# Column halves for the sums of squares ahead of the MLPs, and ScalarE's gains in the second layer's mixer update

### What does this kernel compute?

```python
def rmsnorm(x, g):
    y = x * lax.rsqrt(jnp.mean(x * x, axis=-1, keepdims=True) + EPS)
    return y * g

for l in range(2):
    mix = hybrid_mixer(rmsnorm(h, norm_mix_pre[l]), ...)
    h = h + rmsnorm(mix, norm_mix_post[l])
    ff = squared_relu_mlp(rmsnorm(h, norm_mlp_pre[l]), w_mlp_up[l], w_mlp_down[l])
    h = h + rmsnorm(ff, norm_mlp_post[l])
return h[:, N_META:]
```

### Which lines change?

Ahead of the MLPs (`norm == PRE_MLP`), a piece's two tiles of squares are multiplied by 64 columns of the ones each, into the lower and the upper 64 rows of the bank, in place of two products with all 128 columns into all rows. A block's bank then holds two half sums, each repeated on 64 rows. ScalarE copies it into `acc`, TensorE multiplies `acc` by all the ones into the same bank, and the logarithm divides by 64 times as much. In the second layer's mixer update, ScalarE multiplies the mixer's output by the norm's gains ahead of VectorE, which then adds the old `h` in one instruction for both tiles.

```diff
+                if norm == PRE_MLP:
+                    for half in range(2):
+                        rows = slice(64 * half, 64 * half + 64)
+                        ins = nc.tensor.matmul(sum_bank(l, norm, b)[rows], ones[:, rows], sq(t, n)[:, half, :], start=first, stop=last,
+                                               skip_group_check=True)
+                    ins.then_inc(halves_done if last else sq_read, 1)
+                    return
                 nc.tensor.matmul(sum_bank(l, norm, b), ones[:, :], sq(t, n)[:, 0, :], start=first, stop=False)
...
+            def whole_sum(l, norm, b):
+                pe.wait_ge(halves_copied, halves_before(l, norm, b) + 1)
+                nc.tensor.matmul(sum_bank(l, norm, b), ones[:, :], acc[:, of_norm(l, norm).cols(b)], start=True, stop=True).then_inc(sum_done, 1)
...
+                    if norm == PRE_MLP and n % QT == (2 if t is FULL else 1) and n > QT:
+                        whole_sum(l, norm, n // QT - 1)
                 for k in range(QT, KT):
                     hi_passes(1, t.nb - 1, k)
+                if norm == PRE_MLP:
+                    whole_sum(l, norm, t.nb - 1)
                 for k in range(QT, KT):
                     ins = lo_pass(1, t.nb - 1, k)
...
             def log_mean(l, norm, b):
+                repeated = 64 if norm == PRE_MLP else 1
...
+            def copy_halves(l, norm, b):
+                act.wait_ge(halves_done, halves_before(l, norm, b) + 1)
+                nc.scalar.activation(acc[:, of_norm(l, norm).cols(b)], sum_bank(l, norm, b), ACT.Copy).then_inc(halves_copied, 1)
...
             def last_sum(l, norm):
+                if norm == PRE_MLP:
+                    copy_halves(l, norm, of_norm(l, norm).nb - 1)
...
+                def out_times_gain(b, us):
+                    for u in us:
+                        y, m = Y[:, KT - late + u, t.cols(b)], KT - late + u
+                        act.wait_ge(sq_y, total(squares, l, phase) + whole(l, phase) + b * late + u + 1)
+                        nc.scalar.activation(y, y, ACT.Copy, scale=par[:, l, P_GMIXPOST + m:P_GMIXPOST + m + 1]).then_inc(out_gained, 1)
...
                     new_piece(2)
+                    out_times_gain(1, range(late))
                     root(norm, 1)
                     new_piece(3)
                     new_piece(4)
-                    log_mean(l, norm + 1, 0)
+                    copy_halves(l, norm + 1, 0)
                     new_piece(5)
                     new_piece(6)
+                    log_mean(l, norm + 1, 0)
+                    new_piece(7)
                     inv_root(l, norm + 1, 0)
-                    new_piece(7)
...
+                    if t is LAST:
+                        ins = V.tensor_tensor(y, y, old, ALU.add)
-                    for k in range(2):
+                    for k in range(0 if t is LAST else 2):
                         ins = V.scalar_tensor_tensor(out=y[:, k], in0=y[:, k], scalar=par[:, l, gain + m + k:gain + m + k + 1],
                                                      in1=old[:, k], op0=ALU.mult, op1=ALU.add)
```

More of the change, by code:

```diff
@@ L456, in stream, with halves_before @@
             return dram[m:m + 2, :, t.first + b * t.bn:t.first + (b + 1) * t.bn].rearrange("k p n -> p k n")
+        def halves_before(l, norm, b):
+            return NB * l + b
         def sum_bank(l, norm, b):
@@ L476, in trunk_kernel @@
         sum_done, sum_read = sem("sum_done"), sem("sum_read")
+        halves_done, halves_copied = sem("halves_done"), sem("halves_copied")
         rs_ready = sem("rs_ready")
@@ L498, in trunk_kernel @@
         y_scaled, y_new, y_gained = sem("y_scaled"), sem("y_new"), sem("y_gained")
+        out_gained = sem("out_gained")
         h_stored = sem("h_stored")
@@ L1404, in log_mean @@
             def log_mean(l, norm, b):
+                repeated = 64 if norm == PRE_MLP else 1
                 act.wait_ge(sum_done, sum_index(l, norm, b) + 1)
-                nc.scalar.activation(rs[:, of_norm(l, norm).cols(b)], sum_bank(l, norm, b), ACT.Ln, scale=1.0 / D, bias=eps[:, 0:1])\
+                nc.scalar.activation(rs[:, of_norm(l, norm).cols(b)], sum_bank(l, norm, b), ACT.Ln, scale=1.0 / (D * repeated), bias=eps[:, 0:1])\
                     .then_inc(sum_read, 1)
+            def copy_halves(l, norm, b):
+                act.wait_ge(halves_done, halves_before(l, norm, b) + 1)
+                nc.scalar.activation(acc[:, of_norm(l, norm).cols(b)], sum_bank(l, norm, b), ACT.Copy).then_inc(halves_copied, 1)
             def inv_root(l, norm, b):
@@ L1506, in update @@
                     squares_of(0, range(late))
+                    if t is LAST:
+                        out_times_gain(0, range(late))
                 if last:
@@ L1550, in update @@
                     root(norm, 2)
[L1551 to L1559, removed]
+                    if phase == 0:
+                        new_piece(5)
+                        new_piece(6)
+                        copy_halves(l, norm + 1, 0)
+                        new_piece(7)
+                        new_piece(8)
+                        log_mean(l, norm + 1, 0)
+                        new_piece(9)
+                        new_piece(10)
+                        copy_halves(l, norm + 1, 1)
+                        inv_root(l, norm + 1, 0)
+                        new_piece(NX - 1)
+                        log_mean(l, norm + 1, 1)
+                        inv_root(l, norm + 1, 1)
+                    else:
+                        new_piece(5)
+                        new_piece(6)
+                        log_mean(l, norm + 1, 0)
+                        for n in range(7, NX - 1):
+                            new_piece(n)
+                        log_mean(l, norm + 1, 1)
+                        inv_root(l, norm + 1, 0)
+                        inv_root(l, norm + 1, 1)
+                        new_piece(NX - 1)
             for n in range(2):
@@ L1733, in _, with tile_times_gain @@
                     load_old(n, h_out[l - 1] if l > 0 else x_in, out)
+                def tile_times_gain(m):
+                    y = Y[:, m, out.all()]
+                    act.wait_ge(sq_y, total(squares, l, 0) + m + 1)
+                    nc.scalar.activation(y, y, ACT.Copy, scale=par[:, l, P_GMIXPOST + m:P_GMIXPOST + m + 1]).then_inc(out_gained, 1)
                 for m in range(whole(l, 0)):
                     square_out(l, m, J_O + m, 0)
+                    if l == L - 1 and m >= 1:
+                        tile_times_gain(m - 1)
+                if l == L - 1:
+                    tile_times_gain(whole(l, 0) - 1)
                 update(l, 0, h_out[l - 1] if l > 0 else x_in, h_mid[l])
@@ L2008, in block_out, with when_gained @@
                 ins.then_inc(block_free if b < t.nb - 1 else ps_free[j % 2], 1)
+            def when_gained(l, n):
+                m, b = piece(n)
+                late = m + 1 - whole(l, 0)
+                dve.wait_ge(out_gained, m + 2 if late < 0 else whole(l, 0) + b * LATE[l][0] + late + 1)
             def add_halves(n):
@@ L2049, in new_piece @@
                         dve.wait_ge(y_gained, b * late + m + 2)
+                    if t is LAST:
+                        when_gained(l, n)
                     V.tensor_tensor(y, y, rs[:, c].unsqueeze(1).to_broadcast([128, 2, t.bn]), ALU.mult).then_inc(y_scaled, 1)
```

### What does the profiler show before the change?

One profiled execution on the slowest core, in us unless ns is written; L12 is line 12 of the kernel. 1 busy time (PEld: TensorE's weight loads), 2 busy tenths in 40 slices (PEclk: granted clock), 3 DMA queues, 4 the chain that ended last, 5 costly groups with the idle time before them and its releaser, 6 DMA issues.

```text
span 2209.4 us, 34577 instructions
## 1 busy us (share of the span) xinstructions
PE 2186.9 (99%) x13888; PEld 1990.1 (90%) x13888; DVE 1640.6 (74%) x1649; ACT 899.8 (41%) x1053; POOL 342.9 (16%) x195
## 2 busy tenths in 40 slices
PE   8999999999999999999999999999999999999998
PEld 7999989999999999999989999887788888888888
DVE  7788635576878877979687886354768779779897
ACT  4564424352433433333354653242524433433435
POOL 3333215112000000000313322151130000000000
PEclk9999999999999999999999999999999999999999
DMA  4111102255653654554341111022556544643744
GB/s 145 41 54 32 37 20 96 73 180 191 252 183 138 221 187 160 194 202 172 110 142 42 53 39 39 20 96 69 179 208 231 190 182 168 237 171 127 253 152 153
DMA packets 126928, 300.49 MB, mean 136 GB/s; under 512 B 9840, under 2 KB 29552, under 8 KB 126832
## 3 DMA queue, kind: packets, MB, share of 16 engines
q1 hardware_dynamic: 59568, 172.58, 21.9%
q10 hardware_dynamic: 67264, 126.55, 16.7%
HBM read 265.24 MB, written 33.85 MB: 135 GB/s over the span
## 4 chain that ended last, share of the span: by engine, by line
PE 87%; DVE 8%; ACT 2%; issue 2%; DMA 0%; POOL 0%; SPq 0%; DVEq 0%; ACTq 0%; POOLq 0%
PE banks L808 26%; PE banks L1142 23%; PE banks L1179 22%; PE banks L978 5%; PE banks L865 3%; DVE lr L2205 1%; PE banks L870 1%; PE banks L1279 1%; PE banks L853 1%; PE banks L852 1%; PE banks L1286 1%; PE banks L1256 1%; PE banks L1235 1%; PE banks L1294 1%; DVE xc L2234 1%
## 5 line engine op out<-in xcount | busy, mean ns | idle before, releaser
L808 PE MATMUL banks<-X,w_hl 128*128 128x348 f32 (+3 forms) x3264 | 556.9, 329 | 0.0
L808 PEld LDWEIGHTS banks<-X,w_hl 128*128 128x128 f32 x3264 | 522.8, 188 | 17.1 <-issue 3.0
L1142 PE MATMUL banks<-X,w_hl 128*128 128x260 f32 (+1 forms) x2268 | 363.4, 320 | 0.0
L1142 PEld LDWEIGHTS banks<-X,w_hl 128*128 128x128 f32 x2268 | 323.9, 188 | 34.1 <-DVE Y L2468 0.4
L1179 PE MATMUL banks<-sum_hi,w_hl 128*128 128x260 f32 (+1 forms) x1440 | 310.5, 320 | 0.0
L708 POOL TENSOR_SCALAR w_hl<-w_raw 128x1024 fp32r<-128x1024 f32 x59 | 69.5, 1178 | 1155.8 <-PE banks L1142 515.7
L1179 PEld LDWEIGHTS banks<-sum_hi,w_hl 128*128 128x128 f32 x1440 | 223.6, 188 | 21.1
L1179 PE MATMUL banks<-sum_lo,w_hl 128*128 128x260 f32 (+1 forms) x720 | 191.1, 320 | 0.0
L712 POOL TENSOR_TENSOR w_hl<-w_raw,w_hl 128x1024 fp32r<-128x1024 f32 x59 | 174.6, 2959 | 4.9
L1795 ACT ACTIVATE sum_hi<-hid 128x1040 fp32r<-128x1040 f32 (+1 forms) x72 | 76.8, 1066 | 200.1 <-PE banks L1179 200.1
L2537 DVE TENSOR_TENSOR Y<-banks,Y 128x520 f32<-128x520 f32 (+1 forms) x144 | 122.5, 872 | 21.6 <-PE banks L1179 20.8
(11 more groups left out here) (271 smaller groups left out, 3706.9 us busy)
## 6 DMA issues: line engine op xcount, KB each, us to landing
w_raw<-w_units SPq DMA_DIRECT2D x142, 512.0 KB, 3.5
r<-w_units SPq DMA_DIRECT2D x88, 512.0 KB, 4.0
X<-t_mem ACTq DMA_DIRECT2D x52, 520.0 KB, 5.5
X<-t_mem ACTq DMA_DIRECT2D x52, 512.0 KB, 5.4
X<-t_mem SPq DMA_DIRECT2D x32, 520.0 KB, 5.6
X<-t_mem SPq DMA_DIRECT2D x32, 512.0 KB, 5.8
t_extra<-t_mem ACTq DMA_DIRECT2D x19, 520.0 KB, 4.4
t_extra<-t_mem ACTq DMA_DIRECT2D x19, 512.0 KB, 5.3
```

The source lines that it names most:

```text
L808: ins = nc.tensor.matmul(out[:, b, lead:t.width(b)], wp, xp[:, b * t.bn + lead:b * t.bn + t.width(b)], start=first and n == 0, stop=last a ...
L1142: ins = nc.tensor.matmul(banks[:, first + b, 0:t.block], wp, xp[:, b * t.block:(b + 1) * t.block], start=opens and (half, kk, i) == (0, 0, ...
```

### What were the times without the change?

| what | value |
|---|---|
| time, median of 3 runs | 2210.37 us (2210.19 to 2212.29) |
| the profiled execution: time, span | 2211.12 us, 2209.4 us |
| TensorE products: busy, share | 2186.9 us, 99% |
| VectorE: busy, share | 1640.6 us, 74% |
| ScalarE: busy, share | 899.8 us, 41% |
| chain that ended last | PE 87%, DVE 8%, ACT 2% |

### What did the forecast say?

TensorE, busy 99% of the span, was taken to bound both stages; -4.0 - 2.8 + 3.4 + 4 = +0.6 us, less about 2 us for overlap, gave about -1.4 us: 2209.0 us, between 2203.0 and 2215.0.

### Did it help?

The edit hardly moved the run time (+0.14%).

| | before | after |
|---|---|---|
| time, median of 22 runs | 2211.91 us (2210.19 to 2213.57) | 2214.85 us (2211.94 to 2216.69) |
| ratio, 95% interval | | 1.0014 [1.0008, 1.0020] |
| the profiled execution: time, span | 2211.12, 2209.4 us | 2212.42, 2210.5 us |

The profiled execution of the changed kernel is one of the shorter ones: its span is only 1.1 us longer than before.

The account below looks back on a forecast made before the run.

Parts of the forecast that it names:

- Two parallel halves save time, less a change of shape: MLP column sums: a 512-column piece costs 1.2 us for 1.7 (4 us saved), a 348-column one 0.93 for 1.16 (2.8).
- The whole sums, and a wait of about 2 us a layer: Whole sums cost 1.7 + 1.7 us; TensorE idles about 2 us per layer before the third product, 4 in all.
- worse than its length: Last whole sum, behind twelve product passes: logarithm starts about 3.5 us after the last half sum, delaying the third product.
- The sum: Both layers' stages: -4.0 - 2.8 + 3.4 + 4 = +0.6 us, less about 2 us, about -1.4 us.
- since VectorE's shorter pieces and the waits partly overlap: Reason given for taking about 2 us off the +0.6 us total, giving about -1.4 us.
- the case that had been given the highest chance: Whole kernel's time within 0.2% of before, chance 0.50; faster by over 0.2% had 0.28, slower 0.22.
- ScalarE's gains fall into its idle time: Multiplying by gains fits ScalarE's idle time and takes only about 0.2 us a piece from VectorE.
- The strongest way to the other side: Changes of the array's shape cost 0.5 us a piece and the final wait stands in full, giving 2216 us.

### Why was the prediction wrong?

**The main cause.** The change replaces each block's sums by half sums, a copy by ScalarE and a whole sum on TensorE. For the last block that whole sum is queued behind twelve product passes, eight of which have not begun when the copy is done. The norm's factor is what VectorE needs to free the first set of output banks, so the MLP's third product waits 1.9 us for that set in each layer, where it had not waited. Up to the third products TensorE gets through 2.95 us sooner than before; the two waits take 3.77 us, and some 2 us more are lost behind them. With the last block alone summed as before the change, both waits were gone and the kernel took 2210.32 us, beside 2214.85 for the whole change and 2211.47 for the kernel before on the same chip.

**Two parallel halves save time, less a change of shape: right, in size too.** The prediction gave 0.5 us for a piece of 512 columns and 0.23 for one of 348, with 0.35 us lost around each group where the array changes shape. Measured: 0.52 (3.98 us a piece for 4.50), and 0.24 (from one piece's start to the next 2.85 us for 3.09).

**The whole sums, and a wait of about 2 us a layer: right.** The waits are 1.90 and 1.87 us, and in the second layer the logarithm starts 3.9 us after the last half sum (1574.14 for 1570.27), where about 3.5 had been forecast (before the change it is 0.04 us; the prediction had read 0.2). The term that the prediction called "worse than its length" is the one that decides.

**The sum: +0.6 us by its own terms, and wrong from there on.** These were 6.8 us saved on the pieces, against 3.4 for the whole sums and 4 for the two waits. The prediction then took "about 2 us" off "since VectorE's shorter pieces and the waits partly overlap", for which it had no row. There is no such overlap: the waits stand in full, and the two stretches, each from the first pass of the MLP's first products to the first pass of its third, are together 0.82 us longer than before (38.76 and 36.97 us for 37.93 and 36.98). Left at +0.6 the sum would have been right for the stretches within 0.3 us, in part by luck: the net saving is 2.95 us for 3.4, the waits are 3.77 for 4, and the two misses cancel in part. The subtraction is the step that failed, and it turned the sign: 2.9 us slower in place of 1.4 us faster. The time still lies inside the stated range, up to 2215.0 us, and within 0.2% of before, the case that had been given the highest chance.

**What a wait costs: missed.** The prediction priced a wait at its length. The measured loss is 2.9 us, and the stretches hold 0.8 of it. In the kernel before with nothing but such a wait added, by four copies on ScalarE that serve nothing, the stretches grew by 3.7 us and the median by 5.9. Part of the difference is TensorE's clock: in a second trace of the changed kernel it is granted at half for 3.4 us behind each of the two waits, and that execution is 4.0 us longer than before, 0.8 us in the stretches and 3.1 in the two parts of the kernel that follow the waits. In the first trace of the changed kernel there is no such fall, and the span is 1.1 us longer. The mean granted clock of whole executions points the same way. It is 0.997 in 11 of the changed kernel's 33 executions, in 2 of 11 with ScalarE's gains taken back, and in 2 of 8 of the kernel before with the wait added. With the waits filled by product passes that serve nothing it is 0.997 in none of 11, and without the wait (the kernel before, the change with the last block summed as before, ScalarE's gains alone) in none of 82. Of the changed kernel's 33 the seven at 0.999 have a median of 2212.94 us, the 11 at 0.997 one of 2215.12. As that mean also holds TensorE's idle end of the execution, the sizes are a hint only.

How the remaining 2 us divide between the clock and later waits for loads stays open. TensorE waits for loads, 0.4 to 1.5 us in all, in each of the five traces in which the third product starts late, and in none of the other three; why, no run shows. And with the waits filled, the clock did not fall in the trace and the spread shrank from 4.5 to 1.9 us, but the median came down by less than 1 us: the clock alone is not the whole of it.

**ScalarE's gains fall into its idle time: right.** They shorten VectorE's part of a piece by the 0.2 us that had been forecast (1.23 us for 1.42). Alone they left both stretches as they were (37.92 and 36.98 us) and the time at 2211.41 us for 2211.47. With the halves they are worth 0.57 us of the second stretch, since TensorE then runs up against VectorE: it waits 0.79 us there without the gains and 0.22 with them. In the times this difference does not show (2214.44 us without the gains, 2214.85 with them).

**The strongest way to the other side** was priced at 2216 us, with changes of shape of 0.5 us a piece and the wait in full. By the prediction's own terms that comes to about 2214 us: 0.15 us more for each of 20 pieces, on top of +0.6. The final wait did stand in full, but the changes of shape cost no more than was allowed; the rest came from behind the waits.

### What carries over to other kernels?

On an engine that is busy 99% of the time, saved passes count only up to the next result that it waits for: follow the last element of the shortened work through copy, logarithm and release to the next instruction of the busy engine, and leave the last block in the form with the shortest chain. A wait put into a saturated TensorE is to be priced above its length: here 3.7 us of waits cost 5.9. And a term with no row behind it does not belong in the sum, above all one that turns the sign.

### What did the runs show of the hardware?

- Plain float32 products of two 64-column halves overlap, but going into that shape and back costs about 0.35 us a group at both lengths measured: four passes of 512 columns cost 1.2 us for 1.72 and four of 348 0.93 for 1.17, where halves of the old times would be 0.86 and 0.58. The Trainium skill says in "TensorEngine Tiling (Array Packing)", section "Key Properties", that changing the tiling mode drains the engine. These traces agree: the loss is the same for both lengths, and the weights of a group are loaded only as its first pass starts (both at 1554.87), where before the change the load ran 0.23 us ahead (1555.21 for 1555.44). They put the price at 0.35 us.
- A wait of 1.86 to 2.00 us of TensorE in a busy stretch is in some executions followed by 3.4 us at half its granted clock: behind three of seven such waits in four traces (the changed kernel twice, the change without ScalarE's gains, and the kernel before with the wait added). Behind the eighth wait of these traces, of 1.59 us, the clock stayed at 1.00, and so it did at the same places in the four traces without such a wait.
